# Inverses before scan steps in the turn order of a chunked delta-rule scan

**Profile.** One profiled execution on the slowest core, in us unless ns is written; L12 is line 12 of the kernel. 1 busy time (PEld: TensorE's weight loads), 2 busy tenths in 40 slices (PEclk: granted clock), 3 DMA queues, 4 the chain that ended last, 5 costly groups with the idle time before them and its releaser, 6 DMA issues.

```text
span 2004.5 us, 31159 instructions; the slowest of 8 cores (1974.9 to 2004.5 us)
## 1 busy us (share of the span) xinstructions
PE 1475.4 (74%) x11252; PEld 985.1 (49%) x11252; DVE 947.0 (47%) x1885; ACT 714.3 (36%) x1318; POOL 400.6 (20%) x426
## 2 busy tenths in 40 slices
PE   0734357899599999577875443678995999987887
PEld 0522223456389888333343222334654989873333
DVE  0455621234656777323453555211455676772345
ACT  2433348544223333211233333684442333332110
POOL 0200000033345353100001000000434444430000
PEclk9966669999799999788997676799996999998999
DMA  9600074462001001644105000403400000005333
GB/s 211 84 9 7 6 88 50 44 81 23 11 1 22 15 9 23 95 64 59 26 8 104 9 7 9 75 1 43 68 12 11 1 23 22 7 17 95 63 64 105
DMA packets 92837, 83.62 MB, mean 42 GB/s; under 512 B 10512, under 2 KB 86288, under 8 KB 92688
## 3 DMA queue, kind: packets, MB, share of 16 engines
q0 software_dynamic: 66144, 58.04, 21.5%
q1 hardware_dynamic: 26544, 23.59, 4.1%
HBM read 128.90 MB, written 10.75 MB: 70 GB/s over the span
## 4 chain that ended last, share of the span: by engine, by line
PE 57%; DVE 13%; DMA 10%; ACT 9%; issue 8%; POOL 2%; DVEq 0%; ACTq 0%; POOLq 0%
PE pp L665 8%; PE pp L670 8%; PE pp L751 6%; DMA wr<-w_in 5%; ACT arena L920 4%; PE pp L403 4%; DVE arena L1061 4%; PE pp L746 3%; PE pp L546 3%; PE pp L761 2%; DMA wr<-w_mod 2%; DVE arena L1069 2%; DVE stat L1072 2%; PE pp L495 2%; DMA wm<-w_mod 2%
## 5 line engine op out<-in xcount | busy, mean ns | idle before, releaser
L1566 POOL DMA_DIRECT2D wr<-w_in x32 | 28.3, 889 | 737.8 <-PE pp L456 189.6
L751 PE MATMUL pp<-hT,wr 128*128 128x512 bf16 x608 | 150.3, 392 | 33.0 <-DMA wr<-w_in 33.0
L920 ACT ACTIVATE arena<-pp 128x1024 bf16<-128x1024 f32 x160 | 156.9, 1022 | 40.3 <-PE pp L495 39.4
L1061 DVE TENSOR_TENSOR arena<-twoI,pp 128x512 f32<-128x512 f32 x112 | 76.8, 685 | 145.2 <-PE pp L665 125.1
L1061 DVE TENSOR_TENSOR arena<-pp,arena 128x512 f32<-128x512 f32 (+1 forms) x93 | 64.2, 690 | 164.1 <-ACT arena L1041 162.6
L485 PE MATMUL psb<-identb,arena 128*96 128x128 bf16 x160 | 21.2, 314 | 155.4 <-DVE arena L1061 146.6
L999 ACT COPY arena<-pp 128x512 f32<-128x512 f32 x80 | 46.9, 586 | 225.6 <-PE pp L670 225.6
L670 PE MATMUL pp<-arena 128*128 128x128 f32 x768 | 107.8, 283 | 10.4 <-DVE arena L1061 7.3
L751 PEld LDWEIGHTS pp<-hT,wr 128*128 128x128 bf16 x608 | 60.5, 100 | 110.3 <-issue 42.7
L1041 ACT ACTIVATE arena<-pp 128x512 f32<-128x512 f32 x76 | 45.4, 597 | 185.5 <-PE pp L751 185.5
L665 PE MATMUL pp<-arena 128*128 128x128 f32 x768 | 109.5, 287 | 2.0 <-DVE arena L1061 1.8
(11 more groups left out here) (316 smaller groups left out, 3100.3 us busy)
## 6 DMA issues: line engine op xcount, KB each, us to landing
wr<-w_in POOLq DMA_DIRECT2D x30, 1024.0 KB, 14.0
wm<-w_mod POOLq DMA_DIRECT2D x16, 512.0 KB, 7.7
wr<-w_br POOLq DMA_DIRECT2D x6, 1024.0 KB, 12.4
wr<-w_mod POOLq DMA_DIRECT2D x4, 1024.0 KB, 38.3
x<-xin SPq DMA_DIRECT2D x8, 512.0 KB, 17.0
wr<-w_o POOLq DMA_DIRECT2D x4, 1024.0 KB, 12.6
y<-x SPq DMA_DIRECT2D x8, 512.0 KB, 2.7
nckv<-arena SPq DMA_DIRECT2D x16, 128.0 KB, 1.7
```

The costliest lines, as they stand in the source:

```text
L751: x = pe.matmul(out=gl[:], lhsT=wgp[:, kc, (oc_ % 4) * 128:(oc_ % 4 + 1) * 128], rhs=hT[:, kc, hf * 512:(hf + 1) * 512], start=(kc == 0), ...
L920: act.activation(out=PT[idx % 2], in_=SP2.tile("S", l, idx)[:], func=AF.Exp, scale=SC).then_inc(*act_attn.up(("PT", l, idx)))
L1061: return dve.tensor_tensor(out=out, in0=in0, in1=in1, op=op)
```

**Starting point.**

| | us |
|---|---|
| time, median of 3 runs | 2001.69 (1999.66 to 2006.38) |
| profiled execution, its own time | 2006.33 |
| span of its slowest core (core 4) | 2004.5 |
| spans of all cores | 1974.9 to 2004.5 |
| TensorE matmuls busy | 1475.4 (74%) |
| VectorE busy | 947.0 (47%) |
| ScalarE busy | 714.3 (36%) |
| GpSimd busy | 400.6 (20%) |

**Reference program.**

```python
def _gdn_chunk(q, k, v, g, beta, s0):
    ...
    A = jnp.where(strict, jnp.einsum('nbhid,nbhjd->nbhij', kb, kc) * decay, 0.0)
    eye = jnp.eye(C, dtype=A.dtype)
    Tinv = lax.linalg.triangular_solve(A + eye, jnp.broadcast_to(eye, A.shape),
                                       left_side=True, lower=True, unit_diagonal=True)
    u = Tinv @ vb
    w = Tinv @ (kb * jnp.exp(gc)[..., None])
    def step(S, xs):
        qi, ki, ui, wi, gi, di = xs
        v_new = ui - wi @ S
        att = jnp.einsum('bhid,bhjd->bhij', qi, ki) * di
        o = (qi * jnp.exp(gi)[..., None]) @ S + att @ v_new
        gl = gi[..., -1:]
        S = S * jnp.exp(gl)[..., None] + jnp.einsum('bhcd,bhce->bhde', ki * jnp.exp(gl - gi)[..., None], v_new)
        return S, o
    S, o = lax.scan(step, s0, (qc, kc, u, w, gc, decay))
```

**Change tried.** In the list of parts the inverses are put before the scan's steps, in the same way in the programs of TensorE, ScalarE and VectorE. The functions themselves are unchanged.

```diff
@@ TensorE, -726,8 +726,8 @@
             def gdn(l):
                 g_sums(l)
                 for s_ in range(-2, 9):
-                    parts = [g_scan(l, s_, d) for d in range(2) if 0 <= s_ < 8]
-                    parts += [g_inverse(l, s_ + 1, d) for d in range(2) if 0 <= s_ + 1 < 8]
+                    parts = [g_inverse(l, s_ + 1, d) for d in range(2) if 0 <= s_ + 1 < 8]
+                    parts += [g_scan(l, s_, d) for d in range(2) if 0 <= s_ < 8]
                     parts += [g_decay(l, s_ + 2, d) for d in range(2) if s_ + 2 < 8]
                     parts += [g_out(l, 2 * (s_ - 5) + i) for i in range(2) if s_ >= 5]
                     in_turn(*parts)
```

**Effect.** The kernel now needs 2.0% more time.

The changed kernel takes 2041.74 us (median of 4 runs, 2040.13 to 2046.69) where the kernel before takes 2002.89 us (4 runs): 38.9 us more, ratio 1.0197 with a 95% interval of 1.0179 to 1.0215. The forecast was 2008 us, range 2000 to 2016. The spans of the eight cores were 1974.9 to 2004.5 us and are 2011.5 to 2045.0 us.

What follows compares the result with a forecast made beforehand. It took TensorE as nearly full, with VectorE holding each phase's first third. Terms 4.2 - 1.8 + 0.7 gave 3.1 us lost a layer, 6.2 us in all: 2008 us, range 2000 to 2016.

Steps and rivals of the forecast that it cites:

- The scan is bound by TensorE, with VectorE's block in the first third of each phase: Scan phases: TensorE nearly full, but the first third is VectorE's, a solid block behind a subtraction after 0.38 us idle.
- ScalarE's order stays the same: ScalarE's program: order the same in effect, since its scan and inverse operations fall in different turns; no time counted.
- In even phases the merges start about 2 us later, a loss of 1.7 us: VectorE, even phases after the first: subtraction first, waiting for the transpose; 1.7 us lost in two phases a layer.
- In the last even phase a loss of 0.8 us: VectorE, last such even phase of a layer: same late block of merges, 0.8 us lost; 4.2 us with the others.
- In odd phases it is about even: VectorE, odd phases: decay multiplications go behind the subtraction, but the scan's first products no longer precede the inverse's; about even.
- The accumulator's add behind the subtraction wins 0.6 us in three phases: VectorE, phases adding to the output accumulator: the 0.68 us add no longer delays the subtraction; 1.8 us gained a layer.
- On TensorE the scan's short products lose 0.1 us a phase: TensorE: the scan's short products move by half a turn, 0.1 us lost a phase, 0.7 us a layer.
- The rival, that the late start is absorbed in the rest of the phase: Inverse chain keeps running, absorbing the late start; add's 3.6 us and waits won: 1996 us; chances: faster 0.1, within 0.3% 0.4.

**Why the prediction was wrong.**

The main cause of the 38.9 us that were lost (a phase is one pass through the list of parts, and the scan has phases 0 to 7 in each layer): on VectorE the change puts the state's decay multiplications, and in even phases the merges of the states, behind the inverse's subtractions and so into the time in which GpSimd makes its two products a direction. Operations of VectorE with both operands in the on-chip memory and GpSimd's products hold each other up: a multiplication takes 1.51 to 1.65 us instead of 0.68. VectorE falls behind, TensorE waits for it, 1.49 and 1.42 us in an odd phase, and in most phases its granted clock then falls to the lower of its two levels. The proof is the changed kernel with all its orders kept and only GpSimd's products held back in phases 0 to 4: 2006.1 us instead of 2041.7, ratio to the kernel before 1.0003. The same hold in the kernel before the change won 1.2 us each in phases 2 and 4, where that kernel has a collision of its own, and nothing in phases 0, 1 and 3.

Between the changed kernel without and with this hold, on core 4, the 36.2 us that phases 0 to 4 of both layers lost to the collision divide so: up to the second iteration's subtraction 21.5 us (1.7 to 1.8 us in phases 0, 1 and 3, 2.7 us in 2 and 4), and from there to the third's 14.7 us, of which eight of the ten phases lost 1.3 to 2.95 us each and two nothing. The second part is the clock: phase 4 ran in both forms within one run, with the same waits before it and all other engines in step to 0.01 us, and took 5.90 us there at a mean granted clock of 0.81 and 4.35 us at 1.00. Over the 8 us behind that subtraction the clock was 1.00 in a phase that lost nothing, 0.79 and 0.81 in two that lost about 1.5 us, and 0.57 in the one that lost 2.95 us.

- *The scan is bound by TensorE, with VectorE's block in the first third of each phase.* Right, and the block is where the loss began.
- *ScalarE's order stays the same.* Right, it is the same instruction for instruction.
- *In even phases the merges start about 2 us later, a loss of 1.7 us.* Right in size, and that by luck: the second iteration's subtraction came 1.8 us later, and phase 2, where the clock didn't fall in the first layer, grew by 1.4 us, but not because the merges start later. With GpSimd held in both kernels, that subtraction came 0.2 us later with the change than without it (10.88 and 10.66 us), and the phases took 31.5 us with it and 31.6 and 32.0 us without. So without the collision the whole change cost nothing in these phases. Even with the 0.6 to 0.8 us set against it that TensorE's order won there, the late start was worth well under 1.7 us; what filled the term was the collision, in which a pair of merges took 3.22 us instead of 1.41.
- *In the last even phase a loss of 0.8 us.* Wrong: its last subtraction came 1.3 and 2.4 us earlier in the phase than before in the two layers (in the kernel before, the clock fell in the second of them).
- *In odd phases it is about even.* This is the step that failed: phases 1, 3 and 5, and phase 0 too, which I had not treated, each lost 3.2 to 5.0 us. I had the multiplications run inside VectorE's wait of 1.29 us and before it; they ran before it, and the wait was idle time. That misreading cost little: with GpSimd held, phases 0, 1 and 3 were 0.1 to 0.4 us longer than before, the 1.2 us of work behind the subtraction being nearly balanced by what TensorE's order won. What failed is the length: I moved two operations and kept their 0.68 us, though that was their length at a place where GpSimd was idle. The kernel before had the other price on view, 2.27 us for a pair of merges and 1.65 us for a multiplication in its even phases, against 1.4 and 0.68 alone.
- *The accumulator's add behind the subtraction wins 0.6 us in three phases.* Right: in phases 4, 5 and 6 of both layers the 5.7 us between two subtractions became 5.1.
- *On TensorE the scan's short products lose 0.1 us a phase.* Wrong in sign. With TensorE's order alone changed the kernel took 1995.9 us, ratio 0.9955: about 1 us won in phases 0, 1 and 3, 0.6 to 0.8 us in 2 and 4. The inverse's product no longer stands behind a scan's product that waits for VectorE.
- *The clock* was not in the sum. I had added up waits and taken TensorE's speed as fixed; in the kernel before, the granted clock was 1.00 through phases 0 to 5 of both layers. With the change the falls made 14.7 of the 36.2 us.
- *The rival, that the late start is absorbed in the rest of the phase:* it wasn't; from the third iteration on the subtractions stand as far apart as before, to within 0.5 us, but for the 0.6 us of the add, so nothing else was taken back there.

The Trainium skill, page "SBUF — State Buffer", section "SBUF: two separate sides", states the rule behind the main cause: VectorE operations with two inputs in SBUF (the on-chip memory of this document) and GpSimd operations that read SBUF take one shared port pair in turn, each for its whole length. This trace agrees: a GpSimd product ran from 625.10 to 626.26, and the multiplication that had begun at 625.30 ended at 626.81, 0.55 us behind it; the next GpSimd product, begun at 626.22, ended at 627.83, and the second multiplication at 628.39, 0.56 us behind that. The subtractions that take one operand from PSUM (the memory that TensorE writes its results to) kept their 0.69 us beside GpSimd.

The Trainium skill, page "TensorE: Matmul & The Clock Gate", section "HAM oscillation — how this bites in real kernels", describes waits between groups of products that bring the clock down to half. Its example is a wait of about 3 to 5 us for a DMA. The changed kernel agrees on the fall and differs in the size: two waits of 1.49 and 1.42 us for VectorE were followed by 0.62 over 4.5 us, while one of 1.42 us alone, in the kernel with GpSimd held, left the clock at 1.00.

What stays open: phase 5 of the changed kernel, 4.6 us longer than before in the first layer and 4.5 us in the second. It shows the same two signs (multiplications of 1.52 and 1.65 us, products of 2.04 us behind a wait of 2.02 us), but holding GpSimd there made another wait, so its loss was not isolated. Why the clock falls behind the same waits in one layer and not in the other, and why a fall costs 1.3 to 1.6 us in some phases and nearly 3 us in others, wasn't tried. That the waits bring the falls is argued from their order in time; no run held TensorE's waits fixed and changed the clock alone.

**What to carry to other kernels.**

Before an operation is moved, look at what other engines do at the place it goes to: its length in the rows is the length beside its old neighbours, and for VectorE and GpSimd on the same memory it more than doubled here. Judge a change of order engine by engine, since the same edit can win on one and lose more on another: here TensorE's half alone was worth 9 us and VectorE's half alone cost 56. And where TensorE is nearly full, a new wait can cost more than its length, since the clock may fall behind it: here delays of 21.5 us became a loss of 36.2 us.

**What the runs showed of the hardware.**

- Two VectorE multiplications of 128x512 fp32, both operands in on-chip memory, took 1.51 and 1.65 us beside GpSimd's bf16 products and 0.68 us each alone; a GpSimd product took 1.61 us instead of 1.16. Two merges of states took 3.22 us instead of 1.41.
- Two waits of TensorE of 1.49 and 1.42 us within 4 us were followed by a granted clock of 0.62 over 4.5 us; eight fp32 products took 2.04 instead of 1.13 us. With the wait of 1.42 us alone the clock stayed at 1.00.
- The same program with the same waits (1.78, 0.51 and 1.42 us) had the fall in one layer's phase and not in the other's (0.81 and 1.00 over 9 us), a difference of 1.55 us.
